# Padding the 64-wide TensorE operands of an HGRN2 mixer to 80

### Which function is being tuned?

```python
def hgrn2_mixer(x, w_in, lb, g_gain, w_out):
    """HGRN2: S_t = diag(f_t) S_{t-1} + (1-f_t) i_t^T ; o_t = S_t^T q_t, gated."""
    B, L, _ = x.shape
    q, f, i, g = jnp.split(x @ w_in, 4, axis=-1)
    q = jax.nn.silu(q.astype(jnp.float32)) * (A_DK ** -0.5)
    fg = lb + (1.0 - lb) * jax.nn.sigmoid(f.astype(jnp.float32))
    log_f = jnp.log(fg)
    k = 1.0 - fg
    v = i.astype(jnp.float32)
...
        b = jnp.cumsum(lf, axis=2)
        decay = jnp.exp(jnp.where(causal, b[:, :, :, None, :] - b[:, :, None, :, :], -jnp.inf))
        scores = jnp.einsum('bhtd,bhsd,bhtsd->bhts', qc, kc, decay)
        o = (jnp.einsum('bhts,bhsv->bhtv', scores, vc)
             + jnp.einsum('bhtd,bhdv->bhtv', qc * jnp.exp(b), S))
        b_last = b[:, :, -1, :]
        S = (jnp.exp(b_last)[..., None] * S
             + jnp.einsum('bhsd,bhsv->bhdv', kc * jnp.exp(b_last[:, :, None, :] - b), vc))
...
    o = rms_norm(o, g_gain) * jax.nn.silu(g.astype(jnp.float32)).reshape(B, L, A_HEADS, A_DV)
    return o.reshape(B, L, D_MODEL).astype(x.dtype) @ w_out
```

### What does the change do?

The buffers QS, KP and PX grow from 64 to 80 in their side part, and the added columns of QS and KP are set to zero once. All products that had a stationary operand of 64 columns (levels 16 and 32 of the side tile, the cross term, the side part of queries times state) or of 64 rows (cross scores times values) now have one of 80. The level products read columns that exist already, and their extra output rows are read by nobody; the moving operand of the levels stays as wide as it was. ScalarE and VectorE compute the same columns as before, and the eviction of the cross term takes 80 rows. The seventh level has no side product.

```diff
--- before.py
+++ after.py
@@ -393,13 +393,13 @@
             KF = sb("KF", [P, GROUP * SEG], F32, st)
             PB = sb("PB", [P, GROUP * SEG], F32, st)
             E = [sb(f"E{i}", [P, GROUP * SEG], F32, st) for i in range(2)]
-            QS = sb("QS", [P, GROUP, OWN + CHUNK], F32, st)
+            QS = sb("QS", [P, GROUP, KEYS], F32, st)
             QS2 = sb("QS2", [P, GROUP, OWN], F32, st)
-            KP = sb("KP", [P, GROUP, CHUNK], F32, st)
+            KP = sb("KP", [P, GROUP, SIDE], F32, st)
             DP = sb("DP", [P, GROUP, 1], F32, st)
             MP = [sb("MP0", [P, GROUP * LW], F32, st), sb("MP1", [SIDE, GROUP * SIDE // 2], F32, st)]
             PM = [sb("PM0", [P, GROUP * OWN], F32, st), sb("PM1", [SIDE, GROUP * SIDE], F32, st)]
-            PX = sb("PX", [CHUNK, GROUP * OWN], F32, st)
+            PX = sb("PX", [SIDE, GROUP * OWN], F32, st)
             V = [sb(f"V{t}", [P, GW], F32, st) for t in range(2)]
             VH = [sb(f"VH{i}", [P, GW], F32, st) for i in range(2)]
             GS = [sb(f"GS{t}", [P, GW], F32, st) for t in range(2)]
@@ -655,14 +655,14 @@
             for a in range(GROUP):
                 cols = slice(a * P, (a + 1) * P)
                 nc.tensor.matmul(bank[4][:, cols], PM[0][:, cols], V[0][:, cols], start=True, stop=False)
-                nc.tensor.matmul(bank[4][:, cols], PX[:, cols], V[1][0:CHUNK, cols], start=False, stop=False)
+                nc.tensor.matmul(bank[4][:, cols], PX[:, cols], V[1][0:SIDE, cols], start=False, stop=False)
                 m = nc.tensor.matmul(bank[4][:, cols], QS2[:, a, :], S[:, cols], start=False, stop=True)
             m.then_inc(o_mm, 1)
             for a in range(GROUP):
                 cols = slice(a * P, (a + 1) * P)
                 nc.tensor.matmul(bank[5][0:SIDE, cols], PM[1][:, a * SIDE:(a + 1) * SIDE], V[1][0:SIDE, cols],
                                  start=True, stop=False, skip_group_check=True)
-                m = nc.tensor.matmul(bank[5][0:CHUNK, cols], QS[:, a, OWN:], S[:, cols], start=False, stop=True,
+                m = nc.tensor.matmul(bank[5][0:SIDE, cols], QS[:, a, OWN:], S[:, cols], start=False, stop=True,
                                      skip_group_check=True)
             m.then_inc(o_mm, 1)
 
@@ -786,8 +786,8 @@
                 m = nc.tensor.matmul(bank[4][:, a * LW:(a + 1) * LW], own, halves(own, h)[1], start=True, stop=True)
                 if i < SIDE_LEVELS:
                     n = SIDE if h <= META // 2 else CHUNK
-                    side = e[:, a * SEG + OWN:a * SEG + OWN + n]
-                    m = nc.tensor.matmul(bank[5][0:n, a * n // 2:(a + 1) * n // 2], side, halves(side, h)[1],
+                    side = e[:, a * SEG + OWN:a * SEG + KEYS]
+                    m = nc.tensor.matmul(bank[5][0:SIDE, a * n // 2:(a + 1) * n // 2], side, halves(side[:, 0:n], h)[1],
                                          start=True, stop=True)
             m.then_inc(l_sc, 1)
 
@@ -796,7 +796,7 @@
             pe.wait_ge(x_op, g + 1)
             pe.wait_ge(l_mp, (g + 1) * NL)
             for a in range(GROUP):
-                m = nc.tensor.matmul(bank[4][0:CHUNK, a * OWN:(a + 1) * OWN], KP[:, a, :], QS[:, a, 0:OWN],
+                m = nc.tensor.matmul(bank[4][0:SIDE, a * OWN:(a + 1) * OWN], KP[:, a, :], QS[:, a, 0:OWN],
                                      start=True, stop=True)
             m.then_inc(x_mm, 1)
 
@@ -943,13 +943,13 @@
                         act.wait_ge(l_up, (g + 1) * NL)
                         if g > 0:
                             act.wait_ge(o_mm, 2 * g)
-                        nc.scalar.activation(QS[:, :, :], seg(PB)[:, :, 0:OWN + CHUNK], ACT.Exp)
+                        nc.scalar.activation(QS[:, :, 0:OWN + CHUNK], seg(PB)[:, :, 0:OWN + CHUNK], ACT.Exp)
                         nc.scalar.activation(DP[:, :, :], seg(PB)[:, :, OWN + CHUNK - 1:OWN + CHUNK], ACT.Exp)\
                             .then_inc(x_q, 1)
                         act.wait_ge(x_d, g + 1)
-                        nc.scalar.activation(KP[:, :, :], KP[:, :, :], ACT.Exp).then_inc(x_k, 1)
+                        nc.scalar.activation(KP[:, :, 0:CHUNK], KP[:, :, 0:CHUNK], ACT.Exp).then_inc(x_k, 1)
                 act.wait_ge(x_mm, g + 1)
-                nc.scalar.activation(PX[:, :], bank[4][0:CHUNK, :], ACT.Copy).then_inc(x_ev, 1)
+                nc.scalar.activation(PX[:, :], bank[4][0:SIDE, :], ACT.Copy).then_inc(x_ev, 1)
 
         def level_scalar(act, g, i):
 
@@ -1038,12 +1038,13 @@
                 dve.wait_ge(o_mm, 2 * g)
             prev = seg(PB)[:, :, OWN:OWN + CHUNK]
             end = seg(PB)[:, :, OWN + CHUNK - 1:OWN + CHUNK].broadcast_to([P, GROUP, CHUNK])
-            nc.vector.tensor_tensor(KP[:, :, :], end, prev, ALU.subtract).then_inc(x_d, 1)
+            nc.vector.tensor_tensor(KP[:, :, 0:CHUNK], end, prev, ALU.subtract).then_inc(x_d, 1)
             dve.wait_ge(x_q, g + 1)
-            nc.vector.tensor_tensor(QS[:, :, :], QS[:, :, :], seg(QT)[:, :, 0:OWN + CHUNK], ALU.mult)\
+            nc.vector.tensor_tensor(QS[:, :, 0:OWN + CHUNK], QS[:, :, 0:OWN + CHUNK], seg(QT)[:, :, 0:OWN + CHUNK],
+                                    ALU.mult)\
                 .then_inc(x_qs, 1)
             dve.wait_ge(x_k, g + 1)
-            nc.vector.tensor_tensor(KP[:, :, :], KP[:, :, :], seg(KF)[:, :, OWN:OWN + CHUNK], ALU.mult)
+            nc.vector.tensor_tensor(KP[:, :, 0:CHUNK], KP[:, :, 0:CHUNK], seg(KF)[:, :, OWN:OWN + CHUNK], ALU.mult)
             dve.wait_ge(x_qs, g + 1)
             nc.vector.tensor_tensor(QS2[:, :, :], QS[:, :, 0:OWN], DP[:, :, :].broadcast_to([P, GROUP, OWN]),
                                     ALU.mult).then_inc(x_op, 1)
@@ -1173,6 +1174,8 @@
             nc.gpsimd.memset(minus_half[:, :], -0.5)
             nc.gpsimd.memset(seg(KF)[:, :, KEYS:SEG], 0.0)
             nc.gpsimd.memset(seg(QT)[:, :, KEYS:SEG], 0.0).then_inc(pads, 1)
+            nc.gpsimd.memset(QS[:, :, OWN + CHUNK:KEYS], 0.0)
+            nc.gpsimd.memset(KP[:, :, CHUNK:SIDE], 0.0)
             nc.gpsimd.memset(seg(PB)[:, :, KEYS:SEG], 0.0).then_inc(pads, 1)
 
             pool.wait_ge(c_lb, 6)
```

### Where does the old version spend its time?

The page is one execution under the profiler, slowest core; times in us unless marked ns, Lnnn a source line. Parts: engine busy times, 40 slices in busy tenths (PEclk is TensorE's granted clock), DMA queues, the critical chain, the costliest instruction groups (busy, mean ns, idle before and its releaser), DMA issues.

```text
span 729.1 us, 10851 instructions; the slowest of 8 cores (712.8 to 729.1 us)
## 1 busy us (share of the span) xinstructions
PE 688.2 (94%) x3418; PEld 552.4 (76%) x3418; DVE 455.5 (62%) x590; ACT 357.1 (49%) x521; POOL 151.2 (21%) x107
## 2 busy tenths in 40 slices
PE   6999999999999999999977999999999789899995
PEld 4677878887787778887754999889977677777774
DVE  3541387764520578747855487677675345899994
ACT  4541365546242656545524354554345644666860
POOL 0055520000254500001130000000005621244440
PEclk9999999999999999999988999999999769999999
DMA  7971389724441422256488397556617556799960
GB/s 222 276 194 46 117 133 156 182 89 125 141 151 45 131 75 85 72 178 205 160 212 283 104 310 250 189 194 219 222 59 189 214 190 219 226 273 323 366 252 29
DMA packets 35735, 129.54 MB, mean 178 GB/s; under 512 B 4080, under 2 KB 4288, under 8 KB 35680
## 3 DMA queue, kind: packets, MB, share of 16 engines
q1 hardware_dynamic: 32256, 116.73, 47.4%
q0 software_dynamic: 3008, 11.62, 9.7%
q10 hardware_dynamic: 416, 0.50, 0.2%
HBM read 124.50 MB, written 4.33 MB: 177 GB/s over the span
## 4 chain that ended last, share of the span: by engine, by line
PE 81%; DMA 6%; DVE 5%; ACT 3%; issue 3%; DVEq 0%; SPq 0%; ACTq 0%
PE bank L568 15%; PE bank L570 15%; PE bank L569 15%; PE bank L1383 8%; DMA raw<-in_weights 5%; PE bank L1486 4%; PE bank L1487 4%; PE bank L1488 4%; PE bank L1384 4%; DVE WL L539 3%; ACT WH L530 2%; PE bank L786 2%; PE bank L645 2%; DMA R<-in_weights 1%; PE bank L790 1%
## 5 line engine op out<-in xcount | busy, mean ns | idle before, releaser
L539 DVE TENSOR_TENSOR WL<-raw,WH 128x1024 fp32r<-128x1024 f32 x142 | 183.0, 1332 | 70.4 <-ACT WH L530 70.2
L530 ACT ACTIVATE WH<-raw 128x1024 fp32r<-128x1024 f32 x157 | 157.3, 1050 | 25.6 <-DMA raw<-in_weights 22.3
L568 PE MATMUL bank<-WH,XB 128*128 128x512 f32 (+1 forms) x280 | 113.0, 403 | 7.9 <-DVE WL L539 6.4
L570 PE MATMUL bank<-WH,XB 128*128 128x512 f32 (+1 forms) x280 | 110.1, 393 | 0.0
L569 PE MATMUL bank<-WL,XB 128*128 128x512 f32 (+1 forms) x280 | 110.1, 393 | 0.0
L568 PE MATMUL bank<-WH,XRH 128*128 128x512 f32 x224 | 90.3, 403 | 0.6 <-DVE WL L539 0.6
L569 PE MATMUL bank<-WL,XRH 128*128 128x512 f32 x224 | 88.8, 397 | 0.0
L570 PE MATMUL bank<-WH,XRL 128*128 128x512 f32 x224 | 88.8, 396 | 0.0
L539 DVE TENSOR_TENSOR XRL<-raw,XRH 128x1024 fp32r<-128x1024 f32 x28 | 37.6, 1348 | 80.9 <-ACT XRH L530 80.9
L1383 PE MATMUL bank<-XB,WH 128*128 128x416 f32 x288 | 87.3, 368 | 0.0
L1384 PE MATMUL bank<-XB,WL 128*128 128x208 f32 x288 | 74.3, 258 | 0.0
(11 more groups left out here) (213 smaller groups left out, 1091.1 us busy)
## 6 DMA issues: line engine op xcount, KB each, us to landing
raw<-in_weights SPq DMA_DIRECT2D x157, 512.0 KB, 5.7
raw<-in_hist SPq DMA_DIRECT2D x28, 512.0 KB, 5.3
bias_raw<-in_weights SPq DMA_DIRECT2D x15, 512.0 KB, 12.4
out_raw<-in_weights SPq DMA_DIRECT2D x8, 512.0 KB, 12.3
bias_scratch<-AO POOLq DMA_DIRECT2D x1, 3712.0 KB, 41.6
R<-in_weights SPq DMA_DIRECT2D x6, 512.0 KB, 10.8
side_raw<-in_weights SPq DMA_DIRECT2D x6, 512.0 KB, 12.0
gainB<-in_ln_gain POOLq DMA_DIRECT2D x4, 512.0 KB, 5.9
```

The lines of the kernel that those rows point to most:

```text
L530: nc.scalar.activation(hi, raw_of(u), ACT.Copy).then_inc(hi_done, 1)
L539: nc.vector.tensor_tensor(lo, raw_of(u), hi.bitcast(F32), ALU.subtract)\
L568: nc.tensor.matmul(to, sh, wh, start=one, stop=False)
L570: m = nc.tensor.matmul(to, sl, wh, start=False, stop=end)
```

### How fast was the old version?

| | |
|---|---|
| time before, median of 3 runs | 730.11 us (727.82 to 731.28) |
| span of the profiled execution | 729.1 us (slowest core; the others from 712.8 us) |
| PE busy | 688.2 us, 94% |
| DVE, ACT, POOL busy | 455.5, 357.1, 151.2 us |
| chain that ended last | PE 81%, DMA 6%, DVE 5%, ACT 3%, issue 3% |
| HBM | 177 GB/s over the span |

### Did it help?

Run time went down by 1.4%.

The kernel takes 720.49 us (median of 4 runs, 719.07 to 722.63) against 730.69 us for the kernel before (median of 4, 727.82 to 733.72). The ratio is 0.986, with a 95% interval of 0.9819 to 0.9901, so 7 to 13 us are gone. The profiled execution has a span of 719.2 us on its slowest core. Some executions, of whatever kernel, are longer because the cores of a die show a lower granted clock than the others, and whole times here leave these out.

A forecast was written before the change was run, and what follows sets the result against it. The prediction took TensorE to bound the mixer. Savings in levels, output blocks and cross term came to 4.33 us a group, 8.7 us for two, less perhaps a few tenths: 721.6 us, range 718.0 to 726.0.

The forecast's parts named there:

- The mixer is bound by TensorE: HGRN2 mixer, about 100 to 345 us: TensorE busy for 243.78 of 245.00 us, so what it saves the stage saves.
- a side operand of 80 columns costs nothing: Mixer levels: one head takes 0.37 us with 80 columns, 0.60 us with 64; 80 costs nothing beside 128.
- The four levels whose side operand had been 64 columns wide: Score products, two levels a group: four pairs each save 0.92 us a level, 1.84 us a group.
- the cross term (own queries against the 64 previous tokens): Mixer: its four products stand together, so only two edges go, saving 0.23 us a group.
- The two output blocks: End of each mixer group: own part saves 1.31 us and side part 0.95 us a group.
- the price of a full product: Output blocks: each full 128x128 product was put at 0.2425 us, from four taking 0.97 us.
- own block (128 own queries): Output block, one group: twelve products should fall from 4.22 to 2.91 us, saving 1.31 us.
- its side block: Output block, one group: eight products should fall from 2.89 to 1.94 us, saving 0.95 us.
- the price of every change: TensorE in the mixer: each change between a 64 and a larger operand costs about 0.115 us.
- Nothing in the mixer takes the gain back: Mixer: no weight load waits are long enough to take back the 8.7 us saved.
- The stages behind the mixer: After the mixer: TensorE's some 31 us of idle time should move with its work, losing perhaps a few tenths.
- The strongest rival: Behind the mixer: transfer-bound weight stream waits longer by what was saved; kernel about 728 us; no separate chance given.

### Why was the prediction right, and what it missed?

The main cause: in the kernel before, TensorE paid for each change between an operand with 64 rows or columns and a larger one, and the padding removes these changes. The kernel went from 730.7 to 720.5 us, ratio 0.986 (0.9819 to 0.9901), and the stretch of the mixer from its first level product to the last product of its output block went from 232.2 to 223.9 us on all eight cores. That it is the change of shape, and not the small product itself, is shown by a kernel that kept every operand at 64 and only put products of one shape together: its mixer took 226.0 us, so 6.2 of the 8.3 us are gained by order alone. One group's own output block fell there from 4.22 to 3.06 us and takes 2.67 us with padding: eight changes cost 1.55 us and two cost 0.39, the same price for each. The price shows in both directions. With the side operands at distances 1 to 8 cut from 80 to 64 columns, which added 64 such changes, the mixer took 239.5 us: 7.3 us for 64 changes, 0.114 us each.

The Trainium skill names a mechanism that would fit: TensorEngine Tiling (Array Packing), Tiling Modes, states that changing the tiling mode drains TensorE, and lists modes of 64 and 32 rows or columns beside the full array. The traces agree as far as they reach: a change costs 0.115 us in a level, and an operand of 80 runs beside one of 128 with no extra time. That an operand of 64 is run in such a mode here, and that the cost is a drain of the array and not another one at the same place, no row shows.

Point by point:

- The mixer is bound by TensorE, so what TensorE saves there is saved. Right. TensorE idled for 1.2 us between 100 and 345 us before, and the saving stands in the mixer's length on each core.
- In the levels (the score products, one own and one side product a head) a side operand of 80 columns costs nothing beside an own one of 128, and one of 64 does. Right, and it had been read from two levels of the same trace (0.37 us a head against 0.60 us). With only the levels at distances 16 and 32 padded, and no buffer changed, each of these four levels fell by 0.9 us, from 2.28 to 1.38 us.
- The sizes. The four levels whose side operand had been 64 columns wide were put at 3.7 us and saved 3.6; the cross term (own queries against the 64 previous tokens) was put at 0.46 us for both groups and saved 0.48 (L645 to L645 across it, 7.68 us before and 7.44 us after, twice). The two output blocks were put at 4.5 us and saved 5.5: one group's went from 7.11 to 4.35 us. The step that was off is the price of a full product. I took 0.2425 us, a quarter of the 0.97 us that the chain has for four products of the state. That runs from the modelled end of a narrower product to the modelled end of the last; from start to start the same four take 0.89 us, and products in a row start every 0.22 us. So one group's own block (128 own queries) was to save 1.31 us and saved 1.55, and its side block 0.95 us and saved 1.21. Nor is 0.115 us the price of every change, as the prediction put it: it is that of the levels, while a change costs 0.15 us between 64 and 80 columns in the side block and 0.195 us between 64 and 128 rows in the own block. The forecast did not suffer by this, since it took the output blocks by their whole lengths. With only that 64-row operand padded the mixer took 229.0 us, 3.2 us less.
- Nothing in the mixer takes the gain back. Wrong. The prediction looked for waits on weights and did not ask what else TensorE would now reach too early. It took VectorE to be busy for half of the stretch and mostly waiting for TensorE; VectorE was busy for 146.54 of 245.00 us, 60%, and its longest waits there, 50.0 and 35.6 us in all, were for ScalarE. Before, the low part of the log gates was ready 0.55 us ahead of TensorE. Now TensorE reaches their product before VectorE has made it, with an idle time of 0.47 us in the row, and the stretch around it is 0.69 us longer in each group (8.60 us in place of 7.91). So 9.6 us were saved (3.6 + 5.5 + 0.5), 1.4 us given back, and 8.3 us are left, to rounding. The two errors, 1.0 us too little and 1.4 us too much, nearly cancel, and that the forecast of 8.7 us for the mixer came so near is in part luck.
- The stages behind the mixer would hand the gain on, less a few tenths. Right within scatter, which is far too wide to show tenths: from the last output product to the end the cores took 387.2 us in the mean before and 386.1 us after. The strongest rival, a weight stream bound by its transfers that takes the gain back, would have lengthened this by some 8 us.

The whole kernel fell by 10.2 us by its medians, and the mixer by 8.3. The interval of the ratio begins at 7 us, so the 1.9 us between the two need no cause, and none is claimed.

### What carries over to other kernels?

A product with 64 rows or columns between larger ones is best read by the distance from start to start and not by its own duration, since the time is lost at the change and shows on its neighbours. Where the padding can be zeros or columns that are there already, padding the operand to 80 removes the cost of the change and adds none of its own (no other size past 64 was tried); where it can't, putting the products of one shape together gives most of it (6.2 of 8.3 us here). A gain on the engine that sets the time should be followed to the next thing that this engine waits for, even where it had not waited for it before: 0.69 us a group went to a VectorE split that had been ready only 0.55 us ahead.

### What did the runs show of the hardware?

Both 64 rows and 64 columns of a stationary operand cost time at the change to and from a larger one. In the output blocks, with moving operands of 128 columns, a change costs 0.195 us for rows (64 against 128) and 0.15 us for columns (64 against 80), whether the changes come at every product or once a block. At the two edges of the cross term it is 0.12 us for columns. With the levels' moving operands of 64 and 32 or 40 columns it is 0.115 us with own and side products in turn, and 0.065 us with four of each in a row. And a wait can cost more than its idle time in the row. With 0.47 us of idle ahead of the gates' product its stretch became 0.69 us longer. Some 0.07 us of the rest are behind the wait, where the next product starts 0.30 us later and not 0.23 us. The other 0.15 us are ahead of it: the last matmul before the wait started at 150.43 us and has its modelled end at 150.82 us, while in an unbroken stream the next would have started at 150.67 us.
